# Order of the stages of eight attention heads in a chain of two transformer blocks

## What was changed

The issue order on three engines changes; instructions and buffers stay the same. TensorE issues the scores of heads 0 and 1 first, and then per head: turning of head h, scores of head h+2, products with the values of head h. ScalarE issues the exponentials of head h+1 ahead of the copy of the turned head h. VectorE issues mask and maxima of head h+1 ahead of the scaling of head h, and then the low part of head h-1.

```diff
--- before.py
+++ after.py
@@ -1408,13 +1408,15 @@
             pe.matmul(b[:, P:384], a_t[:, h, P:T], a_t[:, 8 + h, :], start=True, stop=True)\
                 .then_inc(S("scores"), 1)
 
-        def values(h):
+        def turned(h):
             pe.wait_ge(*S("probs", h + 1))
             wait_from(pe, *S("pt", h - 1))
             for i in range(3):
                 last = pe.transpose(ps[6][:, i * P:i * P + P] if h % 2 == 0 else
                                     ps[7][:, i * P:i * P + P], a_s[:, h % 2, i * P:i * P + P], ident)
             last.then_inc(S("pt_ps"), 1)
+
+        def values(h):
             pe.wait_ge(*S("pt", h + 1))
             wait_from(pe, *S("o_hi", h - 1))
             wait_from(pe, *S("o_copy", h - 1))
@@ -1426,9 +1428,11 @@
             pe.matmul(b[:, P:T], a_v[:, 1, c], pt[:, 2 * P:3 * P], start=False, stop=True)\
                 .then_inc(S("att_o"), 1)
         scores(0)
+        scores(1)
         for h in range(8):
-            if h < 7:
-                scores(h + 1)
+            turned(h)
+            if h < 6:
+                scores(h + 2)
             values(h)
 
     def att_act(act):
@@ -1445,12 +1449,17 @@
             act.wait_ge(*S("o_copy", h + 1))
             act.copy(ah[:, h, :], a_o[:, h % 2, :]).then_inc(S("o_hi"), 1)
 
-        for h in range(8):
+        def exps(h):
             act.wait_ge(*S("row_max", h + 1))
             for tt, c in ((0, slice(0, P)), (1, slice(P, 384))):
                 act.activation(a_s[:, h % 2, c], a_s[:, h % 2, c], ACT.Exp,
                                bias=a_max[:, h % 2, tt:tt + 1], accum_out=a_sum[:, h % 2, tt:tt + 1])\
                    .then_inc(S("exps"), 1)
+
+        exps(0)
+        for h in range(8):
+            if h < 7:
+                exps(h + 1)
             act.wait_ge(*S("pt_ps", h + 1))
             wait_from(act, *S("att_o", h - 1))
             act.copy(a_pt[:, h % 2, :], ps[6 + h % 2][:, 0:384]).then_inc(S("pt"), 1)
@@ -1459,7 +1468,7 @@
         out_parts(7)
 
     def att_dve(dve):
-        for h in range(8):
+        def maxima(h):
             s = a_s[:, h % 2, :]
             dve.wait_ge(*S("scores", h + 1))
             wait_from(dve, *S("pt_ps", h - 1))
@@ -1472,6 +1481,9 @@
             dve.wait_ge(*S("maxes", 2 * h + 2))
             dve.tensor_scalar(a_max[:, h % 2, :], a_max[:, h % 2, :], -1.0, None, ALU.mult)\
                .then_inc(S("row_max"), 1)
+
+        def probs(h):
+            s = a_s[:, h % 2, :]
             dve.wait_ge(*S("exps", 2 * h + 2))
             dve.reciprocal(a_sum[:, h % 2, :], a_sum[:, h % 2, :]).then_inc(S("inv_sum"), 1)
             dve.wait_ge(*S("inv_sum", h + 1))
@@ -1480,6 +1492,12 @@
             dve.wait_ge(*S("probs0", h + 1))
             dve.tensor_scalar(s[:, P:384], s[:, P:384], a_sum[:, h % 2, 1:2], None, ALU.mult)\
                .then_inc(S("probs"), 1)
+
+        maxima(0)
+        for h in range(8):
+            if h < 7:
+                maxima(h + 1)
+            probs(h)
             if h:
                 lo_part(dve, h - 1)
         lo_part(dve, 7)
```

## What the kernel has to compute

```python
def moba_attention(x, w_qkv, w_out):
    q, k, v = jnp.split(x @ w_qkv, 3, axis=-1)
    q = apply_rotary(split_heads(q, nh), inv_freq)
    k = apply_rotary(split_heads(k, nh), inv_freq)
    ...
        s_own = jnp.einsum('bhqd,bhkd->bhqk', q_blk, k_own) * scale
        s_own = jnp.where(k_pos[None, :] <= q_pos[:, None], s_own, NEG_INF)
        s = jnp.concatenate([s_sel.reshape(bsz, nh, qb, topk * bs), s_own], -1)
        p = jax.nn.softmax(s, axis=-1)
    ...
    return o.astype(x.dtype) @ w_out
```

## Where the time went without the edit

| what | value |
|---|---|
| median of three runs | 1979.63 us |
| profiled execution, its own time | 1980.64 us |
| profiled execution, span | 1978.8 us |
| TensorE busy over the span | 91% |
| VectorE, ScalarE busy over the span | 52%, 38% |
| granted clock, 698 to 709, 709 to 720, 720 to 731, 731 to 743 us | 0.84, 0.67, 0.50, 0.64 |
| TensorE, VectorE, ScalarE busy in 709 to 720 us | 5.88, 4.54, 4.29 us |
| share of DMA in these four stretches | 0.01, 0.00, 0.00, 0.00 |
| scores of one head from 719.70 us: first two products, last two | 0.63, 1.06 us |
| turning (three transposes) from 722.67 us | 0.90 us |

### One profiled run, no edit

One profiled execution on the slowest core, in us unless ns is written; L12 is line 12 of the kernel. 1 busy time (PEld: TensorE's weight loads), 2 busy tenths in 40 slices (PEclk: granted clock), 3 DMA queues, 4 the chain that ended last, 5 costly groups with the idle time before them and its releaser, 6 DMA issues. The chain is left out here.

```text
span 1978.8 us, 28615 instructions
## 1 busy us (share of the span) xinstructions
PE 1798.5 (91%) x12218; PEld 1624.2 (82%) x12218; DVE 1025.6 (52%) x1200; ACT 749.9 (38%) x923; POOL 279.5 (14%) x225
## 2 busy tenths in 40 slices
PE   5997978989998858999999999999799899969998
PEld 5994747679986746998899899989588889959996
DVE  2842323365547436555675555555556466654543
ACT  2540111134433342443344444445334334433442
POOL 0106334130003003000220020001100021020000
PEclk7987988989998968999999999999889799989999
DMA  5554444556555503665576466554415224435652
GB/s 185 171 192 151 148 149 149 186 155 187 179 192 167 188 4 102 180 187 192 171 213 183 170 194 187 174 185 155 128 41 185 74 65 124 164 106 166 176 192 85
DMA packets 328835, 306.73 MB, mean 155 GB/s; under 512 B 12001, under 2 KB 286854, under 8 KB 328582
## 3 DMA queue, kind: packets, MB, share of 16 engines
q1 hardware_dynamic: 323168, 294.69, 48.6%
q10 hardware_dynamic: 5270, 9.18, 1.3%
q0 software_dynamic: 272, 1.05, 0.1%
HBM read 303.83 MB, written 1.05 MB: 154 GB/s over the span
## 5 line engine op out<-in xcount | busy, mean ns | idle before, releaser
L376 DVE TENSOR_TENSOR wlo<-raw,whi 128x2048 fp32r<-128x2048 f32 x247 | 585.4, 2372 | 426.1 <-ACT whi L370 425.9
L399 PE MATMUL ps<-ah,whi 128*128 128x256 f32 x2384 | 682.9, 286 | 4.8 <-DVE wlo L376 4.0
L399 PE MATMUL ps<-al,whi 128*128 128x256 f32 x2384 | 678.8, 285 | 0.0
L399 PE MATMUL ps<-ah,wlo 128*128 128x256 f32 x2384 | 678.5, 285 | 0.0
L370 ACT CAST whi<-raw 128x2048 fp32r<-128x2048 f32 x247 | 470.1, 1905 | 258.1 <-PE ps L424 157.1
L399 PEld LDWEIGHTS ps<-ah,whi 128*128 128x128 f32 x2384 | 462.3, 194 | 7.6 <-DVE wlo L376 4.6
L399 PEld LDWEIGHTS ps<-al,whi 128*128 128x128 f32 x2384 | 462.2, 194 | 1.6 <-issue 1.4
L399 PEld LDWEIGHTS ps<-ah,wlo 128*128 128x128 f32 x2384 | 461.9, 194 | 0.0
L730 ACT ACTIVATE f_sig<-ps 128x256 f32<-128x256 f32 x110 | 42.1, 383 | 364.2 <-PE ps L399 344.8
L424 PE MATMUL ps<-whi,fh 128*128 128x512 f32 x440 | 171.5, 390 | 0.0
L424 PE MATMUL ps<-wlo,fh 128*128 128x512 f32 x440 | 171.2, 389 | 0.0
(11 more groups left out here) (349 smaller groups left out, 2055.7 us busy)
## 6 DMA issues: line engine op xcount, KB each, us to landing
raw<-in_f_w SPq DMA_DIRECT2D x132, 512.0 KB, 4.5
raw<-in_w_a SPq DMA_DIRECT2D x132, 512.0 KB, 4.7
raw<-in_w_ada SPq DMA_DIRECT2D x72, 512.0 KB, 4.5
raw<-in_w_in SPq DMA_DIRECT2D x68, 512.0 KB, 4.6
raw<-in_w_b SPq DMA_DIRECT2D x66, 512.0 KB, 4.4
raw<-in_a_w_in SPq DMA_DIRECT2D x32, 512.0 KB, 5.1
raw<-in_b_w_qkv SPq DMA_DIRECT2D x24, 512.0 KB, 4.4
raw<-in_a_w_out SPq DMA_DIRECT2D x8, 512.0 KB, 4.0
```

Source lines behind the costliest of these rows:

```text
L376: dve.tensor_tensor(wlo[:, c % RING, :], raw[:, r % RING, :], whi[:, c % RING, :].bitcast(F32), ALU.subtract).then_inc(S("lo_ready"), 1)
L399: last = pe.matmul(out_ap, a, b, start=(i == 0), stop=(i == n - 1))
```

## On the chip

The kernel needs nearly the same time, 0.43% less.

| what | before | after |
|---|---|---|
| median of five runs | 1978.69 us | 1969.98 us |
| range of the runs | 1977.99 to 1980.09 | 1968.79 to 1971.89 |
| profiled execution, span | 1978.8 us | 1969.7 us |
| first mask of attention to first product of the output projection | 45.98 us | 37.60 us |
| the projection, first to last product's start | 24.34 us | 23.51 us |

The ratio is 0.9957, with a 95% interval of 0.9942 to 0.9971: 8.7 us faster, where 5.4 us was forecast (1974.2 us, range 1970.8 to 1977.4). The direction was right, the size was not.

What follows compares the result with a forecast made beforehand. It took attention's own chain of head after head as the only bound: 7.6 us less mask span, less 2.5 us paid back, net 5.1 us, plus 0.3 us of clock, gave 1974.2 us, range 1970.8 to 1977.4.

Steps and rivals of the forecast that it cites:

- Main cause: VectorE's loop over attention heads: the 1.05 us wait for the exponentials leaves each head, 1.02 us less a head.
- 4.86 us a head: Attention's steady state: a head falls from 5.88 us by 1.02 us to 4.86 us.
- 24.3 us in the sum: Attention: head 7's mask can start 24.3 us after head 2's.
- 0.03 us of gap: VectorE in each head: about 0.03 us of issue gap stays where the 1.05 us wait was.
- the start: First heads of attention: head 2's mask can start about 6.2 us after head 0's, from maxima, scaling, turning and scores.
- the last head: End of attention: pays back about 2.5 us, its scaling sitting behind the turning and splitting of head 6's round.
- 7.6 forecast: Masks from head 0 to head 7: span falls from 38.1 to 30.5 us, 7.6 us less.
- 5.1 forecast: Attention's net saving: 5.1 us, after 7.6 us less mask span and about 2.5 us paid back.
- TensorE's clock: Products behind attention: denser attention may hold full clock a little more, counted as 0.3 us.
- The way to slower: Output projection: half clock some 12 us longer, losing about 6 us, about 1981 us; slower by over 0.2 per cent: 0.03.

## Review

### Why the prediction was right in its mechanism and too small in its size

**Main cause, right.** The prediction said that VectorE waits 1.05 us in every head for that head's exponentials, and that the new order lets them run beside other work. Before the change that wait is 8.4 us in eight heads, and after the change it is gone: the profile shows no idle time before any reciprocal. The time from one mask to the next fell from 5.53 to 4.38 us with a turning (the three transposes) at full clock, and from 5.88 to 4.73 us with one at half clock: 1.15 us at either, the 1.05 us of the wait and 0.1 us more. With TensorE's new order alone the wait stayed (8.4 us) and so did the time, 1979.24 us against 1978.7. With the exponentials of the changed kernel made 0.2 us longer the time did not move, 1969.14 us. The main cause of the measured 8.7 us is that VectorE now masks the next head in this wait; attention carries 8.4 us of the 9.1 us between the two traces. TensorE's scores two heads ahead are the condition: with TensorE's old order and the rest of the change the kernel took 1983.22 us against 1979.16, since the masks of the last five heads then waited another 1.35 to 1.85 us for their scores. ScalarE's part can be left out: 1969.32 us without it, 1969.98 with it.

**The step that failed: 4.86 us a head, from the third head's mask to the last.** The prediction gave each of these five heads 4.86 us, 24.3 us in the sum; measured were 22.39 us, 4.48 each. The head read for the prediction had its turning at half clock, 0.90 us, and the prediction took that for all. After the change four of these five turnings took 0.55 us, and masks were 4.38 us apart with such a head and 4.73 with a slow one. That is 1.4 us of the 1.9 us. The other 0.13 us a head, 0.65 us in five, is the difference of 4.86 to 4.73: the prediction kept 0.03 us of gap where the wait had been, but the reciprocal now starts 0.07 us after the negated maxima have started, while they still run (0.17 us). About 0.1 us was lost again in the first of the five, which took 4.48 us.

**Mis-sized as well: the start and the last head.** The prediction had the third head's mask 6.2 us after the first (its terms of 1.4 twice, 0.9, 0.9 and 1.5 us add up to 6.1); it came 5.43 us after. The two heads' maxima took 2.63 us instead of 2.8. Turning and scores together took 1.87 us (702.08 to 703.95) instead of 2.4: the last two products of the scores were at half clock as counted, 1.06 us, but the turning took 0.56 us instead of 0.9, and the first product of the scores started 0.38 us after it. And it charged 2.5 us for the last head, whose scaling stands behind the splitting of an earlier one; it gave no rows for this term. From the last mask to the end of the last scaling it was 3.32 us before (736.61 to 739.93) and 5.24 us after (726.34 to 731.58), so 1.9 us. Together with the heads: the masks span 10.3 us less (7.6 forecast), less 1.9 (2.5 forecast), which is the 8.4 us of attention (5.1 forecast).

**TensorE's clock, right in kind and too small.** The products behind attention ran at half clock for 4.0 us instead of 5.7, and the projection took 0.8 us less; inside attention two fewer turnings at half clock, from the third head to the last mask, gave 0.7 us. So the clock gave some 1.5 us, where 0.3 us was counted. But it is not the main part: with eight transposes a head that nothing reads, which kept the turnings of both kernels at full clock, all but the last, the medians were still 7.4 us apart, and attention took 45.69 us before and 37.37 us after. The Trainium skill, page "TensorE: Matmul & The Clock Gate", section "Part 1: The HAM clock gate", says that "the default state is throttled, and activity releases the throttle"; the traces agree in that the kernels with these transposes had fewer products at half clock behind attention (2.7 us instead of 5.7 before the change, 0.3 us instead of 4.0 after it); one stage later, behind the layer norm, the changed kernel with them had more.

**The way to slower did not come.** It was a longer stretch of half clock in the projection, 12 us more, for about 1981 us (6 us on top of 1974.2 is 1980.2); the stretch became 1.7 us shorter. The one kernel that did turn slower, the one with TensorE's old order, did so by scores that came late, which the prediction had not named as a danger; it counted scores as a limit at the start alone.

### What to carry to other kernels

In a loop over heads on several engines, look on the engine that closes the loop for the wait on its own result of this round; here work of the next round that was issued into it took the whole wait off the loop, once that work's inputs were issued early enough on TensorE. Change the orders together: TensorE's alone gave nothing here, and VectorE's with ScalarE's made the kernel slower. When a round is read from a trace, read one at each clock level, and sum with each.

### What was not expected of the hardware

- Here two instructions of VectorE that do not depend on each other start closer than the first is long: the reciprocal 0.07 us after negated maxima of 0.17 us, where the scaling that waits for the reciprocal starts 0.20 us after it (714.13 to 714.33). Before the change the reciprocal started 1.22 us after the negated maxima (720.52 to 721.74), so the new order saved 1.15 us there, 0.1 us beside the wait of 1.05 us itself. The Trainium skill, page "VectorE: DVE Perf Modes", section "The DRAIN you can't avoid", says that the next operation waits for the pipe to empty, but that one which is not held starts earlier; the trace agrees with the second.
- Full clock won in one stage was partly lost in the next. With the projection at full clock but for its first 0.3 us, in the kernel after the change with eight transposes a head that nothing reads, the stage behind the layer norm ran 5.5 us at half clock instead of 3.3. Whether it falls so in every execution is open.
